# Attention on TensorE in pairs of steps, with projections and scores around each pair

**Profile.** The page is one execution under the profiler, slowest core; times in us unless marked ns, Lnnn a source line. Parts: engine busy times, 40 slices in busy tenths (PEclk is TensorE's granted clock), DMA queues, the critical chain, the costliest instruction groups (busy, mean ns, idle before and its releaser), DMA issues. The chain is left out here.

```text
span 1467.7 us, 19786 instructions
## 1 busy us (share of the span) xinstructions
PE 1402.5 (96%) x6908; PEld 1150.3 (78%) x6916; DVE 978.5 (67%) x1411; ACT 548.6 (37%) x1116; POOL 586.7 (40%) x475
## 2 busy tenths in 40 slices
PE   4899999899999999999999999999999999999998
PEld 2798777777777888888888788888888887788886
DVE  4676777555563656676755686666777664787768
ACT  3721267455454000010243533333333332564443
POOL 0415834333336445433402227777777775000000
PEclk9999999999999999999999999999999999999999
DMA  9400021111302654344342234444444445876763
GB/s 351 139 15 15 20 80 41 58 37 52 115 23 72 186 130 143 101 115 121 109 145 100 72 115 138 130 132 131 127 130 136 130 134 183 296 251 191 253 231 115
DMA packets 174811, 185.69 MB, mean 127 GB/s; under 512 B 15904, under 2 KB 128648, under 8 KB 174096
## 3 DMA queue, kind: packets, MB, share of 16 engines
q1 hardware_dynamic: 168336, 178.87, 38.7%
q10 hardware_dynamic: 6400, 5.83, 1.2%
HBM read 148.98 MB, written 35.69 MB: 126 GB/s over the span
## 5 line engine op out<-in xcount | busy, mean ns | idle before, releaser
L892 POOL TENSOR_TENSOR ws_lo<-s_tmp,ws_hi 128x512 fp32r<-128x512 f32 x76 | 116.3, 1531 | 87.7 <-ACT ws_hi L1170 87.7
L1460 DVE TENSOR_TENSOR pt_lo<-PS,pt_hi 128x512 fp32r<-128x512 f32 (+3 forms) x128 | 74.5, 582 | 97.6 <-ACT pt_hi L1025 97.2
L1890 PE MATMUL PS<-db_hi,da_hi 128*128 128x512 f32 x308 | 120.5, 391 | 5.2 <-DVE sl L1747 5.2
L1890 PE MATMUL PS<-T_hi,ws_hi 128*128 128x512 f32 x320 | 124.5, 389 | 0.0
L1890 PE MATMUL PS<-T_lo,ws_hi 128*128 128x512 f32 x320 | 124.5, 389 | 0.0
L1890 PE MATMUL PS<-T_hi,ws_lo 128*128 128x512 f32 x320 | 124.5, 389 | 0.0
L1890 PE MATMUL PS<-db_hi,da_lo 128*128 128x512 f32 x308 | 120.3, 391 | 0.0
L1890 PE MATMUL PS<-db_lo,da_hi 128*128 128x512 f32 x308 | 120.3, 391 | 0.0
L1890 PE MATMUL PS<-act_hi,w_hi 128*128 128x512 f32 x288 | 113.1, 393 | 0.8 <-DVE w_lo L1692 0.8
L1890 PE MATMUL PS<-act_hi,w_lo 128*128 128x512 f32 x288 | 112.1, 389 | 0.0
L1890 PE MATMUL PS<-act_lo,w_hi 128*128 128x512 f32 x288 | 112.1, 389 | 0.0
(11 more groups left out here) (311 smaller groups left out, 3701.4 us busy)
## 6 DMA issues: line engine op xcount, KB each, us to landing
dn_raw<-ff_dram SPq DMA_DIRECT2D x66, 256.0 KB, 4.3
adaraw<-in_w_ada_dram SPq DMA_DIRECT2D x32, 512.0 KB, 4.0
wraw<-in_w_in_dram SPq DMA_DIRECT2D x25, 512.0 KB
wraw<-in_w_ffn_in_dram SPq DMA_DIRECT2D x24, 512.0 KB, 5.1
ff_dram<-sl SPq DMA_DIRECT2D x22, 512.0 KB, 5.9
w2t<-in_w_ffn_out_dram SPq DMA_DIRECT2D x22, 512.0 KB, 6.5
w2sum_dram<-w2s SPq DMA_DIRECT2D x11, 1024.0 KB, 5.8
dn_raw<-w2sum_dram SPq DMA_DIRECT2D x44, 256.0 KB, 4.5
```

What stands on the lines that cost most here:

```text
L892: pool.tensor_tensor(ws_hl[i][1][:, :, :], left(par, i), ws_hl[i][0][:, :, :].bitcast(F32), ALU.subtract)\
L1460: nc.vector.tensor_tensor(pt_hl[gp % 3][1][:, 0:n], PS[:, 4 + gp % 2, 0:n], pt_hl[gp % 3][0][:, 0:n].bitcast(F32), ALU.subtract).then_inc( ...
L1890: ins = nc.tensor.matmul(out_ap, lhs[a], rhs[b], start=first and i == 0, stop=last and i == 2)
```

**Timings so far.**

| | before |
|---|---|
| device time, median of 3 | 1469.76 us (1469.72 to 1471.74) |
| the profiled execution's own time | 1469.42 us |
| its span in the profile | 1467.7 us |
| TensorE matmul busy | 1402.5 us (96%) |
| VectorE busy | 978.5 us (67%) |
| ScalarE busy | 548.6 us (37%) |
| GpSimd busy | 586.7 us (40%) |
| TensorE's granted clock, mean | 0.994 |
| first transposed tile to last (copies of the high part) | 173.5 to 472.5 us |
| TensorE busy in 200 to 250 us / 300 to 350 us / 550 to 600 us | 45.44 / 46.88 / 50.00 us |

**Reference program.**

```python
def sliding_window_gqa_sinks(q, k, v, sinks):
    ...
    m = jnp.maximum(jnp.max(s, axis=-1, keepdims=True), sink)
    p = jnp.exp(s - m)
    denom = jnp.sum(p, axis=-1, keepdims=True) + jnp.exp(sink - m)
    p = p / denom
    o = jnp.einsum('bnhgqk,bnkhd->bnqhgd', p, vb.astype(jnp.float32))
    ...

def forgetting_attention(q, k, v, log_f):
    ...
        s = jnp.einsum('bqhd,bkhd->bhqk', qi, k).astype(jnp.float32) * scale
        s = s + jnp.transpose(ci, (0, 2, 1))[..., None] - cum_k[:, :, None, :]
        s = jnp.where((k_pos[None, :] <= q_pos[:, None])[None, None], s, -jnp.inf)
        p = jax.nn.softmax(s, axis=-1)
        return jnp.einsum('bhqk,bkhd->bqhd', p, vf)
    ...
```

**Patch.** TensorE walks the steps in pairs (an even step `base` and the next): fill of the even step; products with values of both steps; transposes of the next two steps; fill of the odd step. The fill of one pair's odd step and of the next pair's even step thus stand back to back. ScalarE and VectorE follow: the emptying of bank 6 comes first in a pair, then the high (or low) parts of both steps, then everything else of the two steps in its old order. The reciprocals (`denominator`), which in branch A stood ahead of the output addition and behind one low part, now stand behind the addition and both low parts. No instruction is added or removed, and the buffers are the same.

```diff
--- before.py
+++ after.py
@@ -1054,12 +1054,9 @@
             nc.scalar.activation(ez[:, :, :], absz[:, :, :], ACT.Exp, scale=-1.0).then_inc(ez_ok, 1)
             act.wait_ge(onep_ok, 1)
             nc.scalar.activation(lnp[:, :, :], onep[:, :, :], ACT.Ln).then_inc(lnp_ok, 1)
-            for gp in range(FIRST, NG + 2):
-                if 0 <= gp < NG:
-                    group_hi(gp)
-                for u, at_step in enumerate(o_step):
-                    if at_step + 1 == gp:
-                        out_half(u)
+            def act_rest(gp):
+                if gp < FIRST:
+                    return
                 for j in evac_at[gp]:
                     if j >= N_PROJ:
                         act.wait_ge(proj_ready, j + 1)
@@ -1077,6 +1074,15 @@
                 for u, at_step in enumerate(o_step):
                     if at_step + 2 == gp:
                         out_send(u)
+
+            for base in range(FIRST - 1, NG + 2, 2):
+                if base - 1 in o_step:
+                    out_half(o_step.index(base - 1))
+                for gp in (base, base + 1):
+                    if 0 <= gp < NG:
+                        group_hi(gp)
+                act_rest(base)
+                act_rest(base + 1)
 
 
             def gate(q, j):
@@ -1511,15 +1517,12 @@
             rope_products(5)
             cum_out_part(1)
             rope_products(6)
-            for gp in range(FIRST, NG + 1):
-                if 0 <= gp < NG:
-                    group_lo(gp)
+            def dve_rest(gp):
+                if gp < FIRST:
+                    return
                 for r in range(A_T):
                     if den_step(r) == gp:
                         denominator(r)
-                for u, at_step in enumerate(o_step):
-                    if at_step + 1 == gp:
-                        out_add(u)
                 if gp in LAST_ROPE:
                     rope_products(N_ROPE - 1, LAST_ROPE[gp])
                 for j in evac_at[gp]:
@@ -1537,6 +1540,15 @@
                 for r in range(N_S):
                     if s_step[r] == gp:
                         score_stat(r)
+
+            for base in range(FIRST - 1, NG + 2, 2):
+                if base - 1 in o_step:
+                    out_add(o_step.index(base - 1))
+                for gp in (base, base + 1):
+                    if 0 <= gp < NG:
+                        group_lo(gp)
+                dve_rest(base)
+                dve_rest(base + 1)
 
 
             def ada_block(a):
@@ -2134,25 +2146,24 @@
             project(5, 0, 3 * KD)
             cumulate(1)
             project(6, 0, 3 * KD)
-            for gp in range(FIRST, NG):
-                between = 0 <= gp < 2 * A_T and gp % 2 == 0 or gp >= 2 * A_T and (gp - 2 * A_T) % (3 * NTOK) == 5
+            def fill(gp):
+                if gp < FIRST:
+                    return
                 for r in range(N_S):
-                    if issue_step[r] == gp and not between:
+                    if issue_step[r] == gp:
                         scores(r)
-                if not between:
-                    for j, first, end in mm_at[gp]:
-                        project(j, first, end)
-                if 0 <= gp + 1 < NG:
-                    transpose_p(gp + 1)
-                if between:
-                    for r in range(N_S):
-                        if issue_step[r] == gp:
-                            scores(r)
-                    for j, first, end in mm_at[gp]:
-                        project(j, first, end)
-                if gp >= 0:
-                    times_v(gp)
-
+                for j, first, end in mm_at[gp]:
+                    project(j, first, end)
+
+            for base in range(FIRST - 1, NG, 2):
+                fill(base)
+                if base >= 0:
+                    times_v(base)
+                    times_v(base + 1)
+                if 0 <= base + 2 < NG:
+                    transpose_p(base + 2)
+                    transpose_p(base + 3)
+                fill(base + 1)
 
             def gates(q):
                 for j in range(4):
```

**Estimate beforehand.** The prediction took attention as bound by TensorE, with only its waits open to change. It summed -5 (output bank), +5 (sliding window) and +5 (second branch) to about +5 us, giving 1474.5 us, range 1465 to 1484.

**After the run.** Change in run time: +0.69%.

| | before | after |
|---|---|---|
| device time, median of 4 runs each | 1470.75 us | 1481.60 us |
| lowest to highest | 1469.72 to 1472.96 us | 1480.01 to 1481.82 us |
| ratio, with 95% interval | | 1.0069 (1.0052 to 1.0087) |
| span of the profiled execution | 1467.7 us | 1479.7 us |
| TensorE's mean granted clock | 0.994 | 0.990 |

What follows compares the result with a forecast made beforehand.

Steps and rivals of the forecast that it cites:

- The gain term: Both branches: values products follow less closely on emptying their output bank; about 5 us back of 6.4 and 3.5 us waits.
- the term for B: Causal branch: back-to-back score rows and earlier transposes cost about 1.8 us, four times: 7 us, less about 2 us, so +5.
- The loss in branch A: Sliding window: reciprocal behind output addition and two low-half splits, its transposes ahead of the projection; about 5 us over 16 pairs.
- its chain behind the products: Sliding window: halves 0.8, additions 0.85, splits 1.4, reciprocal 0.35, scaling 1.84, stated as about 5.4 us; TensorE returns after about 4.9.
- 2 us for idle time already there: Causal branch: about 2 us of the 7 us loss falls into idle time already there, so it is subtracted.
- forecast 1.9, of which 1.2 to remain: Causal branch, last row's transposes: about 1.9 us earlier; some 1.2 us of wait stays after the output wait is swallowed.
- the forecast 0.6: Causal branch, wide score rows back to back: 0.6 us for each head pair added to 5.1 us of such waits.
- The other side: Attention: if scaling and statistics keep up, nearly all output-bank and split waits vanish, about 9 us, ending at 1461; faster 0.17.

**Why the direction was right and the split was not.**

**The terms.** Branch A is the sliding-window attention, branch B the causal one; B runs as four head pairs of 24 steps, numbered 0 to 23. The output bank is the PSUM bank that collects the products of probabilities and values. The high and the low part are the two pieces into which ScalarE and VectorE split the transposed probabilities; a scaled row is a row of probabilities that GpSimd has multiplied by the reciprocal of its sum.

**Main cause.** The change made the kernel 10.85 us slower (1470.75 to 1481.60 us), and most of it is one queue: VectorE took the reciprocal of the softmax denominator behind the output addition and the low parts of both steps, GpSimd therefore scaled the probabilities later, and TensorE, which in pairs asks for the next transposes ahead of the odd step's projection, stood and waited for them. With the even step's reciprocals alone moved to the front of VectorE's pair, the kernel took 1472.73 us, 8.9 us less. (In A that puts them ahead of where they stood before the change, and A then ends 1.4 us earlier than before, so not all of the 8.9 us is the undoing of the loss.) With, besides, five matmuls of projection put ahead of the transposes at one place in each of the four head pairs of branch B, it took 1470.12 us, level with the kernel before (ratio 0.9999, 0.9989 to 1.0008). TensorE's waits for scaled rows in the attention stretch went from 1.5 us before to 11.0 us after, and to 0.2 us with both edits. The first edit shows that the place of the reciprocal is the cause; putting the reciprocals late in the old order, with nothing else changed, cost 28.4 us, which shows the same from the other side but not the size, since it delays them by more than the change did. Two smaller parts come besides: the wide score rows that stand back to back (2.1 us more waits in B) and a stretch at half clock in A (an estimated 2.8 us, and half as long with the reciprocals early).

**What bounds the stretch.** The prediction took TensorE as the bound, with only its waits open to change. That held: its waits in the stretch grew from 22.3 to 30.5 us, 8.2 us of the 10.1 us by which the end of attention lags. By what they were for, in us:

| TensorE waited for | before | after | with both edits |
|---|---|---|---|
| the output bank | 10.3 | 0 | 0 |
| the low part | 3.1 | 10.3 | 11.9 |
| scaled rows | 1.5 | 11.0 | 0.2 |
| the statistics of score rows in B | 7.1 | 9.2 | 9.3 |
| other | 0.3 | 0 | 0 |
| sum | 22.3 | 30.5 | 21.4 |

**The gain from the output bank came, and was mostly not kept.** The prediction expected to get about 5 us back from waits for the emptying of the bank. Those waits, 10.3 us in the stretch, all vanished. But waits for the low part grew from 3.1 to 10.3 us: in a pair the bank is emptied first and the low parts are made after it on the same engine, so TensorE now waits for the next link of the same chain. The longest, at the start of branch A, only changed its name (2.51 us for the bank, 3.11 us for the low part). The two kinds together fell from 13.4 to 10.3 us: 3.1 us of gain, about 1 in A and 2 in B. The gain term is the step that failed. It was 5 us, taken off the sum by itself, while the term for B was already net of the output wait that the wait for the rows swallows; so of the 5 us only about 1 us, that of A, was left to take off. The losses, priced at 5 and 5 us before the gain, were measured at 4.7 and 6.8 us with whatever gain there was.

**The loss in branch A.** The prediction priced it at 5 us, and the 5 us of gain were for both branches; shared by the waits they were taken from, 6.4 and 3.5 us, 3.2 us of them fall to A (an estimate), which leaves A a net loss of 1.8 us. (The terms of its chain behind the products, 0.8, 0.85, 1.4, 0.35 and 1.84, add to 5.24 us, not to the 5.4 it states.) With pairs in A alone the kernel took 4.7 us more. Waits for scaled rows rose from 0.5 to 3.6 us, mostly where it was forecast, in the pairs without a projection to fill (1.58 and 1.05 us; the other three waits are 0.54 us or less). The sum did not hold the clock: right behind a wait of 2.25 us for a low part TensorE ran 6.8 us at half clock, which cost an estimated 2.8 us (5.7 us of matmuls at twice their spacing). The stretch is there in every profiled kernel with pairs in A (3.4 us long with the early reciprocals) and missing with pairs in B alone.

**The loss in branch B.** It was priced at 1.8 us for each head pair, 7 us, less 2 us for idle time already there. With pairs in B alone the kernel took 6.8 us more; its lag grows by 0.6 us on the way into B, by 2.0 to 2.1 us in each of the first three head pairs and not at all in the last. Per head pair: the transposes of step 8 waited 1.63 us for the last scaled row (forecast 1.9, of which 1.2 to remain); the waits around the wide score rows rose from 1.76 to 2.31 us, 0.55 against the forecast 0.6. The mechanism and the sizes of B were right. The 2 us taken off for idle time do not show in the first three head pairs, which cost somewhat more than the 1.8 us forecast; the last adds nothing, which the prediction had not named. Its waits for rows and for statistics are the same as in the others. In the changed kernel the lag rises from 10.1 to 11.5 us by its step 8 and falls back to 10.1 at the end; it is the one head pair during which no score rows of a next one are made. No run isolates why the lag falls there.

**The number.** The measured 1481.60 us lies inside the stated 1465 to 1484 us, but the sum behind it gave 5 us where 10.85 were measured. In the attention stretch the terms come out as about 2.9 us more waits for rows in A, 1.0 us less for bank and low part there, the estimated 2.8 us of half clock, and 6.1 us for B, against a lag of 10.1 us; the range held because it was wide, not because the sum was right.

**The other side.** The way in which the time could have fallen to 1461 us supposed that scaling keeps up. With both edits scaling does keep up, and the time was 1470.12 us: of the 10.3 us that the bank gives back, the low part takes 8.8. The statistics of the score rows did not keep up (2.2 us more waits), and no run took those away, so that condition was met only in half.

**What stays open.** The tail behind attention is 1.9 us longer in the profiled execution (994.5 to 996.4 us from the last product with values). Two half-clock stretches there, one of 3.4 us new and one longer by 3.4 us, go with it; no run isolates why they fall differently, and the profiled kernels with pairs in one branch showed only the second. The tail need not belong to the pairs at all: in the six experiments it was 995.4 to 996.5 us, 996.5 us with both edits, whose whole time is that of before, and the runs of the unchanged kernel alone spread over 4 us (1468.45 to 1472.84 us). Nor was it tried to space the score rows out again; the waits give it about half a microsecond for each head pair. About 0.7 us more for each of the first three head pairs builds up between steps 12 and 23, where the listed waits grow by 0.15 us; no run shows its cause.

**What to carry to other kernels.**

When TensorE's order is changed, list for each engine behind it what now stands ahead of the small instruction that releases the next link: a reciprocal of 0.15 to 0.18 us stood here behind 0.6 to 2.1 us of additions and low parts that it did not need, and moving it ahead of them took 8.9 us off a kernel that had lost 10.85 us. Where one engine makes two links of a chain (empties the bank, then makes the low part), more time for the first is no gain unless the second also starts sooner. The Trainium skill, Perfetto Trace Analysis, section Optimization Strategy, says to take the gaps on the engine to be saturated, find which semaphore and which instruction end them, and make those dependencies start sooner; the trace agrees, as the gap of 1.63 us ended by the scaled row led to the reciprocal, and moving that gave back 8.9 us.

**What the runs showed of the hardware.**

Half clock stood behind the longest waits. In the kernel before, TensorE's granted clock was 1.00 through 236 to 252 us, with waits of at most 1.08 us there; after the change it waited 2.25 us, the clock went to half (1.2 instead of 2.4 GHz) and stayed there for 6.8 us, with matmuls of 512 columns 0.43 us apart instead of 0.23. Near 180.6 us both kernels ran 3.4 us at half clock, behind waits of 2.51 us (before) and 3.11 us (after), and near 1249 and 1259 us behind waits of 5.2 and 5.1 us. It is not the whole account: in the changed kernel the clock also fell for 3.4 us near 839.4 us, where the longest wait in the 20 us before was 0.7 us. With the order of before and late reciprocals, 25.2 us of waits for scaled rows went with a mean clock of 0.987 instead of 0.994 and a time 28.4 us longer. The Trainium skill, Perfetto Trace Analysis, section Matmul Optimizations, says that the matmul engine scales its power with its use, so that matmuls should be executed back to back; the trace agrees for the stretches behind waits of 2.25 us and more, and the one near 839.4 us is not explained by it.

Transposes side by side cost what they cost apart: in the timeline before, one, two, three and four transposes of 128x128 with the first product behind them took about 0.11 us each beyond the product. Eight of them in the kernel with early reciprocals began at 337.85, and the second matmul behind them at 338.99: 1.14 us, less 0.23 us for the first matmul, is again 0.11 us each. Pairs saved no switching.
